# Per-token sums of squares of the attention heads: one run of 24 one-column matmuls becomes four pieces of four

### What does this kernel compute?

```python
k_pe_h = jnp.broadcast_to(k_pe[:, :, None, :], (B, S, N_HEADS, QK_ROPE))
k = jnp.concatenate([k_nope, k_pe_h], axis=-1)
q = rmsnorm_2(q, qk_q_g)
k = rmsnorm_2(k, qk_k_g)
...
scale = QK_DIM ** -0.5
for s0 in range(0, S, Q_BLOCK):
    e = s0 + Q_BLOCK
    s = jnp.einsum("bqhd,bkhd->bhqk", q[:, s0:e], k[:, :e]).astype(jnp.float32) * scale
    mask = jnp.arange(e)[None, :] <= (s0 + jnp.arange(Q_BLOCK))[:, None]
    p = jax.nn.softmax(jnp.where(mask, s, -jnp.inf), axis=-1).astype(v.dtype)
    outs.append(jnp.einsum("bhqk,bkhd->bqhd", p, v[:, :e]))
```

### What does the change do?

The unit `sums` is gone from the table of units, so a head has ten. Its matmuls are issued by a function of their own, `sums(h, i, first)`, four at a time, into 16 spare columns of the bank `po` that `values` also writes (it uses columns 0 to 127). The rotary squares are added into the first 64 rows of the plain query squares by POOL, so that one matmul per tile is enough for the query: 16 matmuls instead of 24. The four pieces stand before the second `k` unit, before and after the first `v` unit, and before the second `v` unit. Before the first piece of a step PE waits until the output that lies in `po` has been copied (`o_copied`), and before `values` of step 4 until the sums have been read (`sums_taken`). Reading the sums, the root and the inverse move from step 3 to step 4. For head 0 all 16 matmuls stand between the second `v` unit and `spread`.

```diff
-HEAD_UNITS = [("q", 0), ("q", 1), ("q_rope", 0), ("q_rope", 1), ("k", 0), ("k", 1), ("v", 0), ("sums", 0), ("v", 1), ("spread", 0), ("spread", 1)]
-UNITS_AT = {0: (0, 1), 1: (2, 3), 2: (4, 5), 3: (6, 7), 4: (8,), 5: (9, 10)}
+HEAD_UNITS = [("q", 0), ("q", 1), ("q_rope", 0), ("q_rope", 1), ("k", 0), ("k", 1), ("v", 0), ("v", 1), ("spread", 0), ("spread", 1)]
+UNITS_AT = {0: (0, 1), 1: (2, 3), 2: (4, 5), 3: (6,), 4: (7,), 5: (8, 9)}
+SUMS_AT = {2: ((5, 0, 0),), 3: ((6, 0, 4), (-6, 2, 0)), 4: ((7, 2, 4),)}
...
-                    elif kind == "sums":
-                        pe.wait_ge(squared, 3 * (h + 1))
-                        for t in range(NX):
-                            at = slice(t * P, (t + 1) * P)
-                            nc.tensor.matmul(out[:, t:t + 1], sq[:, 0, at], S.ones[:, 0:1], start=True, stop=False)
-                            nc.tensor.matmul(out[:, t:t + 1], sq[0:ROPE, 1, at], S.ones[0:ROPE, 0:1], start=False, stop=True)
-                            last = nc.tensor.matmul(out[:, NX + t:NX + t + 1], sq[:, 2, at], S.ones[:, 0:1], start=True, stop=True)
...
+                def sums(h, i, first):
+                    if i == 0:
+                        pe.wait_ge(joined, h + 1)
+                    else:
+                        pe.wait_ge(squared, 3 * (h + 1))
+                    for t in range(first, first + 4):
+                        at = P + (NX if i else 0) + t
+                        last = nc.tensor.matmul(po[:, at:at + 1], sq[:, i, t * P:(t + 1) * P], S.ones[:, 0:1], start=True, stop=True)
+                    if i and first:
+                        last.then_inc(summed, 1)
...
+                    if following:
+                        if at in SUMS_AT:
+                            pe.wait_ge(o_copied, u - 1)
...
+                        if following and at == 4:
+                            pe.wait_ge(sums_taken, h + 2)
                         values(u - 1)
...
+            @block.gpsimd
+            def _(pool):
+                for h in range(NH):
+                    pool.wait_ge(squared, 3 * h + 2)
+                    nc.gpsimd.tensor_tensor(sq[0:ROPE, 0, :], sq[0:ROPE, 0, :], sq[0:ROPE, 1, :], ALU.add).then_inc(joined, 1)
...
+                def take_sums(h):
+                    dve.wait_ge(summed, h + 1)
+                    stt(norm[:, h % 2, :], po[:, P:P + 2 * NX], 1.0 / QK, tok[:, :], ALU.mult, ALU.add).then_inc(sums_taken, 1)
```

More of the change, by code:

```diff
@@ L2094, in _ @@
                     tt(halves(lat[:, m, :]), halves(lat[:, m, :]), ps_x[:, :, :], ALU.mult)
-HEAD_UNITS = [("q", 0), ("q", 1), ("q_rope", 0), ("q_rope", 1), ("k", 0), ("k", 1), ("v", 0), ("sums", 0), ("v", 1), ("spread", 0), ("spread", 1)]
-UNITS_AT = {0: (0, 1), 1: (2, 3), 2: (4, 5), 3: (6, 7), 4: (8,), 5: (9, 10)}
+HEAD_UNITS = [("q", 0), ("q", 1), ("q_rope", 0), ("q_rope", 1), ("k", 0), ("k", 1), ("v", 0), ("v", 1), ("spread", 0), ("spread", 1)]
+UNITS_AT = {0: (0, 1), 1: (2, 3), 2: (4, 5), 3: (6,), 4: (7,), 5: (8, 9)}
+SUMS_AT = {2: ((5, 0, 0),), 3: ((6, 0, 4), (-6, 2, 0)), 4: ((7, 2, 4),)}
+SPREAD = HEAD_UNITS.index(("spread", 0))
 BLOCK_ORDER = [7, 0, 6, 1, 5, 2, 4, 3]
@@ L2109, in mla_heads @@
     with ExitStack() as ctx, stage(
-            nc, "w_in0", "w_in1", "unit_done", "free0", "free1", "rope_squared", "squared", "sums_taken", "rooted", "inverted", "head_ready", "scores_done",
+            nc, "w_in0", "w_in1", "unit_done", "free0", "free1", "rope_squared", "squared", "joined", "summed", "sums_taken", "rooted", "inverted", "head_ready", "scores_done",
             "max_done", "exp_done", "probs_done", "turned", "turned_out", "pv_done", "o_copied", "mask_ready", "chain") as sems:
@@ L2113, in mla_heads @@
         unit_done = sems[2]
-        (rope_squared, squared, sums_taken, rooted, inverted, head_ready, scores_done, max_done, exp_done, probs_done, turned, turned_out,
+        (rope_squared, squared, joined, summed, sums_taken, rooted, inverted, head_ready, scores_done, max_done, exp_done, probs_done, turned, turned_out,
          pv_done, o_copied, mask_ready, chain) = sems[5:]
@@ L2133, in _ @@
                     if h >= 2:
-                        sp.wait_ge(unit_done, UPH * (h - 2) + 9)
+                        sp.wait_ge(unit_done, UPH * (h - 2) + 8)
                     sp.dma_start(w[h % 2][:, :, :, :], io["w_head"][h]).then_inc(w_in[h % 2], 16)
@@ L2205, in _ @@
                 for j in range(UPH):
+                    if j == SPREAD:
+                        for i, first in ((0, 0), (0, 4), (2, 0), (2, 4)):
+                            sums(0, i, first)
                     head_unit(0, j)
@@ L2208, in _ @@
                 for u in range(U + 1):
+                    at, following = u % NX, u < U and units[u][0] + 1 < NH
+                    h = units[u][0] if u < U else NH
                     if u + 1 < U:
                         scores(u + 1)
+                    if following:
+                        if at in SUMS_AT:
+                            pe.wait_ge(o_copied, u - 1)
+                        for j in UNITS_AT.get(at, ()):
+                            for unit, i, first in SUMS_AT.get(at, ()):
+                                if unit == j:
+                                    sums(h + 1, i, first)
+                            head_unit(h + 1, j)
+                            for unit, i, first in SUMS_AT.get(at, ()):
+                                if unit == -j:
+                                    sums(h + 1, i, first)
                     if u < U:
-                        h, _b = units[u]
-                        for j in UNITS_AT.get(u % NX, ()) if h + 1 < NH else ():
-                            head_unit(h + 1, j)
                         turn(u)
                     if u >= 1:
+                        if following and at == 4:
+                            pe.wait_ge(sums_taken, h + 2)
                         values(u - 1)
@@ L2239, in head_unit, with root @@
                             act.sem_inc(squared, 1)
-                    elif kind == "sums":
-                        act.wait_ge(sums_taken, h + 1)
-                        nc.scalar.activation(norm[:, h % 2, :], norm[:, h % 2, :], ACT.Sqrt).then_inc(rooted, 1)
+                def root(h):
+                    act.wait_ge(sums_taken, h + 1)
+                    nc.scalar.activation(norm[:, h % 2, :], norm[:, h % 2, :], ACT.Sqrt).then_inc(rooted, 1)
                 def exponential(u):
@@ L2253, in _ @@
                 for j in range(UPH):
+                    if j == SPREAD:
+                        root(0)
                     head_unit(0, j)
@@ L2261, in _ @@
                         head_unit(h + 1, j)
+                    if u % NX == 4 and h + 1 < NH:
+                        root(h + 1)
                     n = (b + 1) * P
@@ L2285, in head_unit @@
                         nc.vector.tensor_copy(v[h % 2][:, 4 * c:4 * c + 4, :].rearrange("p t c -> p (t c)"), src[:, :]).then_inc(done, 1)
[L2286 to L2290, removed]
                     elif kind == "spread":
@@ L2314, in _ @@
                 for j in range(UPH):
+                    if j == SPREAD:
+                        take_sums(0)
+                        inverse(0)
                     head_unit(0, j)
-                    if HEAD_UNITS[j][0] == "sums":
-                        inverse(0)
                 maximum(0)
@@ L2327, in _ @@
                         maximum(u + 1)
+                    if u % NX == 4 and u < U and h + 1 < NH:
+                        take_sums(h + 1)
                     if u >= 1:
```

### What did one profiled run look like?

How to read it: one execution, slowest core, us unless ns; L and a number is a source line. 1 busy time by engine, 2 the same in 40 slices (tenths; PEclk the granted TensorE clock), 3 DMA queues, 4 the chain that set the end, 5 groups by cost and what they waited for, 6 DMA issues and landing times. The chain is left out here.

```text
span 3844.1 us, 50214 instructions
## 1 busy us (share of the span) xinstructions
PE 3521.0 (92%) x21402; PEld 2644.7 (69%) x21402; DVE 1602.2 (42%) x2275; ACT 873.7 (23%) x1558; POOL 1173.3 (31%) x781
## 2 busy tenths in 40 slices
PE   5999969999589999999789999899999997899995
PEld 3888858888478888788677777688788883333332
DVE  4434456666547777722323333311742323111112
ACT  4223332321421010101213333300720112111110
POOL 3222237776224443333410000033343331122221
PEclk7999989999799999999888899899999987999998
DMA  5334365442422111221200000012111318899997
GB/s 232 109 119 139 125 178 148 107 111 70 137 72 60 44 50 50 77 58 48 76 22 12 12 6 6 26 46 59 39 44 50 126 70 351 349 388 370 376 386 289
DMA packets 324486, 484.38 MB, mean 126 GB/s; under 512 B 27256, under 2 KB 275984, under 8 KB 306984
## 3 DMA queue, kind: packets, MB, share of 16 engines
q1 hardware_dynamic: 299240, 443.85, 33.3%
q0 software_dynamic: 18432, 23.12, 1.7%
q10 hardware_dynamic: 6592, 14.19, 1.0%
HBM read 533.04 MB, written 75.96 MB: 158 GB/s over the span
## 5 line engine op out<-in xcount | busy, mean ns | idle before, releaser
L1847 PE MATMUL ps_ff<-ffn_in_high,ff_parts 128*128 128x512 f32 x1376 | 425.8, 391 | 6.6 <-PEq L98 6.6
L2432 POOL CAST w_br_high<-acc 128x1024 fp32r<-128x1024 f32 x56 | 72.9, 1302 | 939.6 <-DMA acc<-in_w_in_dram 531.2
L1847 PEld LDWEIGHTS ps_ff<-ffn_in_high,ff_parts 128*128 128x128 f32 x1376 | 259.6, 189 | 60.9 <-issue 7.0
L1847 PE MATMUL ps_ff<-ffn_in_low,ff_parts 128*128 128x512 f32 x688 | 268.7, 391 | 0.0
L1951 DVE SCALAR_TENSOR_TENSOR acc<-grid,vec,acc 128x1024 f32<-128x1024 f32 x154 | 256.3, 1664 | 5.5
L2835 PE MATMUL mo_ps_h<-mo_w,mo_xT 128*64 128x512 f32 x1024 | 228.4, 599 | 2.4 <-DVE mo_xT L3024 2.4
L3030 DVE TENSOR_TENSOR mo_g<-mo_s,mo_ps_h 128x256 f32<-128x256 f32 x48 | 20.2, 421 | 499.6 <-ACT mo_s L2904 499.6
L1847 PE MATMUL ps_ff<-hidden_high,ff_parts 128*128 128x512 f32 x704 | 219.3, 392 | 7.3 <-DVE hidden_low L1938 7.3
L1833 POOL CAST ff_parts<-acc 128x1024 fp32r<-128x1024 f32 (+1 forms) x66 | 83.1, 1259 | 431.9 <-PE ps_ff L1847 409.6
L2490 PE MATMUL ps_br<-u_high,w_br_high 128*128 128x512 f32 x512 | 203.2, 397 | 10.8 <-POOL w_br_low L2434 10.1
L2490 PE MATMUL ps_br<-u_high,w_br_low 128*128 128x512 f32 x512 | 199.7, 390 | 0.0
(11 more groups left out here) (631 smaller groups left out, 7945.3 us busy)
## 6 DMA issues: line engine op xcount, KB each, us to landing
mo_w<-in_exp_w_dram SPq DMA_DIRECT2D x63, 2048.0 KB, 15.5
mo_w<-in_exp_w_dram SPq DMA_DIRECT2D x63, 1024.0 KB, 9.2
tokp<-tok_scratch SPq DMA_DIRECT2D x20, 896.0 KB, 11.3
pj_w_mod<-in_w_ada_columns_dram SPq DMA_DIRECT2D x32, 512.0 KB, 5.0
acc<-in_w_in_dram SPq DMA_DIRECT2D x32, 512.0 KB, 4.1
DT<-rows_scratch SPq DMA_DIRECT2D x19, 768.0 KB, 8.8
feat<-feat_scratch SPq DMA_DIRECT2D x19, 768.0 KB, 10.1
acc<-in_ffn_w_gate_dram SPq DMA_DIRECT2D x22, 512.0 KB, 6.9
```

Of the source, the lines that this page charges most:

```text
L1847: last = mm(ps[t % sets][:, c, 0:width], rounded(a[:, k, :]), rounded(x[:, k, at:at + width]), start=(k == 0 and j == 0), stop=(k == n - 1 ...
L2432: nc.gpsimd.tensor_copy(rounded(high[:, :, :]), raw[t % 2][:, :, :]).then_inc(high_taken, 1)
```

### What were the times without the change?

| what | value |
| --- | --- |
| median of three runs | 3836.45 us |
| the profiled execution: its own time | 3845.88 us |
| its span from first to last instruction | 3844.1 us |
| PE busy over the span | 3521.0 us (92%) |
| DVE, ACT, POOL busy | 1602.2, 873.7, 1173.3 us |
| mean granted TensorE clock | 0.943 of full speed |
| the stage of the heads, 2005 to 2482 us | 477 us, of which PE is busy 451.27 us |

### What did the forecast say?

PE was taken to bound the stage of the heads. 48 us from heads 1 to 7 plus 2.5 from head 0 make 50.5, so 3786 us against the median of 3836.45; range 3774 to 3812.

### Did it help?

Change in run time: -1.6%.

The changed kernel takes 3780.72 us (median of four runs, 3777.06 to 3782.47), the kernel before 3836.96 us beside it; the ratio is 0.9843 with a 95% interval of 0.9828 to 0.9859. Forecast were 3786 us and a range of 3774 to 3812. A later set, five runs of the changed kernel and nine of the kernel before, gave 3781.11 us and 0.9839 (0.9817 to 0.9860). Single executions of one kernel lie up to some 12 us from its median. Most of this lies outside the stage of the heads. All the rest (span less stage) takes between 3362 and 3376 us over the twelve profiles of this study. So I compare the stage first, and the times second.

What follows compares the result with a forecast made beforehand.

Steps and rivals of the forecast that it cites:

- PE bounds the stage, and what leaves its stream leaves the stage: Stage of the heads: PE busy 451 of 477 us, so time off PE is won if DVE, ACT and POOL deliver.
- A sum matmul costs 0.28 us: Sums on PE: one matmul taken as 0.28 us at full clock, sixteen as 4.5 us; bounds 0.24 and 0.32.
- the sign I had named: New profile, the pieces of four sum matmuls: 1.1 us per piece would show the forecast right.
- the 48 us for heads 1 to 7: PE in heads 1 to 7: 4.5 us from sums plus 2.3 from work behind them, 6.8 per head.
- The clock stays up: PE in heads 1 to 7: short pieces keep 2.4 GHz, so 4.67 us of work behind the sums takes half.
- case 2: Rival, heads 1 to 7: the pieces bring the clock down; 3822 us in all heads, 3804 in half; chance 0.12.
- Head 0 gains 2.5 us, between 1 and 4: Head 0's preparation, v before one run of sixteen sums: 13.8 us against 16.9, taken as 2.5 gained.
- POOL takes 2.4 us and is in time: POOL's rotary addition before the first piece: 2.4 us, 1 to 1.7 to spare; at 4.8, PE waits 0.7 per head.
- No wait for `sums_taken`, none before `spread` but in head 0: Steps 4 to 6: reading the sums is covered, the chain to `spread` has 0.9 us margin; head 0 idles 1.2.
- The 1.89 us of step 6 stay, and a stray fall now and then: PE's wait before step 6's transposes is not won; a clock fall behind it costs 1.8 us, 5 allowed either way.
- Case 3: Rival: the fall comes at the same point of a head whatever PE does; 3807 to 3818 us; chance 0.04.
- Case 5: Rival: slower, by PE's wait on `joined` in step 2 exceeding 7.2 us per head; chance 0.02.

Runs made afterwards that it cites:

- own-columns: Kernel before, with the rotary sums written to eight columns of their own instead of added to the query's, order unchanged: 3837.16 us, one execution.
- grouped run: Kernel before, with rotary sums in columns of their own and the 24 matmuls ordered by kind (eight plain, eight rotary, eight key): 3830.42 us, one execution.

### Why was the prediction right, and by how much it was off?

The stage gained 59.1 us (471.5 to 412.4) where the sum said 50.5; medians moved 56.2. Point by point:

- *PE bounds the stage, and what leaves its stream leaves the stage:* right. Its waits are as before.
- *A sum matmul costs 0.28 us:* this term was mis-sized. The sixteen cost 0.81 + 0.86 + 0.81 + 0.86 = 3.34 us, 0.21 each. The 0.28 was read correctly from a run in which every third matmul had 64 rows, and carried over to a run in which none has; the own-columns and the grouped run show that this change of rows was the surcharge. It is 4.5 - 3.3 = 1.2 us per head, 8 us in all, and below the bound of 0.24 that I had allowed. It also shows in the sign I had named, 1.1 us per piece: the pieces take 0.81 to 0.87. With it the 48 us for heads 1 to 7 become 56; measured are 53.9 (59.1 less head 0's 5.2). Of the 2 us between, 0.6 are a wait named below and about as much the units next to a piece (`v` takes 1.87 us from start to start where it took 1.84); the rest I didn't trace. An estimate of the shares, per head: 24 matmuls at full clock would have taken 6.6 us and took 9.04, and 2.3 us were lost behind them, so 4.8 us are the clock, and 6.6 - 3.3 = 3.3 us the matmuls, 2.2 of it for the eight that are gone and 1.1 for the lower price.
- *The clock stays up:* right, and the reason too: it was the sums that brought it down. Four of the six periods are at 1.00, two at 0.97. Pieces of 0.8 us and runs of eight (1.9 us) leave it alone, a run of sixteen brings it down in six of seven heads, and so does the first piece of 2.4 us. But the argument against case 2, that PE had done nothing but sums for over 3 us before the falls, came from head 0 and head 1 alone. In the kernel before, the fall comes 2.4 to 4.0 us after a head's first sum, the earliest in head 3, 2.41 us after its first sum. The window up to it, PE alone:

```profile
2182.53:2184.94 2.41, 2.41 (x20) 1.00 0.00 0
```

  So it was closer than a chance of 0.12 for case 2 suggests: without POOL's addition case 2 came true in part, as the run with 24 matmuls shows.
- *Head 0 gains 2.5 us, between 1 and 4:* it gained 5.2 (30.7 us from the first matmul to the first scores, now 25.4), outside its bounds. The sixteen took 3.6 us, not 5.5: they were cheaper, and at that price they were over before the clock fell. In the second profile the clock stayed down for 10.2 us after them, which made the stage 3.3 us longer, so how much head 0 gains is partly a matter of luck. In the first profile the gap behind them, 1.16 us, and `spread` at half clock, 3.6, were as forecast; the wait for DVE was 1.4, not 1.8.
- *POOL takes 2.4 us and is in time:* 2.35 us. The run with two additions gave 0.47 us of wait and 0.73 per head, where 0.7 was said.
- *No wait for `sums_taken`, none before `spread` but in head 0:* right. In head 0's step 5 the inverse on DVE ends at 2069.41 and PE starts `spread` at 2070.19, 0.8 us later; 0.9 was said.
- *The 1.89 us of step 6 stay, and a stray fall now and then:* right; two falls before, two after.
- *Case 3, the fall is not the sums' doing:* refuted by the changed kernel itself. The Trainium skill's page "TensorE: Matmul & The Clock Gate" (section "What's actually happening") explains a slow clock by an idle array. Here it fell in the grouped run too while PE counted as busy for all of 3.20 us, and did not fall once the runs were short, so the measurement decides. The small distance between 3.16 and 3.47 us, which spoke for case 3, was chance: over all heads it is 2.4 to 4.0.
- *Case 5, slower by the wait on `joined`:* nothing of it; the margin measured is 1.6 us.

Missed altogether, though small: PE waits 0.21 us before the first `k` unit for DVE's scaling of the rotary queries, in every head. It was there before the change with 0.12 us.

### What carries over to other kernels?

Price a matmul from a row with the same neighbours: on PE it is start-to-start distance that counts, and it depends on whether the next one uses the same number of rows. The long run of one-column matmuls cost twice here, by itself and by the slower clock of the dense work behind it. If such a run can't be avoided, make it shorter with work of another engine first, and then cut it up: here the first alone gave 47.9 us, the second alone 12.1, and with pieces of 2.4 us nothing in four of seven heads. Look at the clock in every head before you argue from one. Moving a run in front of a wait in order to cover the wait is of no use if the covering work then goes at half clock.

### What did the runs show of the hardware that was not expected?

- Weights of 128 and of 64 rows in turn: 0.28 to 0.30 us per one-column fp32 matmul, against 0.20 to 0.22 us where all have 128 rows, at 2.4 GHz; at 1.2 GHz 0.48 against 0.43. Why the change costs that much is not shown by any run.
- The granted clock fell from 2.4 to 1.2 GHz while PE counted as busy all the time, in and behind runs of one-column matmuls: in the kernel before in every head, 2.4 to 4.0 us after the first of 24, and for 10.2 us each time.
- With POOL adding beside it for about a microsecond, DVE's scaling of the rotary queries (L2314), which reads PSUM, takes 743 ns on average, L2282 before took 742. Here the two did not hinder each other.
- The rest of the program, which no edit touched, took between 3362 and 3376 us in twelve profiles. What varies there stays open.
